# Latent attention of a hybrid transformer step: squares, sums and norms of the second half of the latent queries moved in among the first units

## The chip, the cores and the metric

The kernel runs on one core of one Trainium2 chip. The metric is the device time of one execution, in microseconds (us). TensorE multiplies matrices and transposes tiles, ScalarE applies functions, VectorE does elementwise work and reductions, GpSimd small work here, SyncE starts transfers. Each engine works through its own queue in the order in which the program gives it, and semaphores tell one engine that another has come far enough.

## The reference

One layer for 512 prompt rows and 64 sample rows that share all weights; the sample rows also see 128 cached rows. What matters here is the latent attention with its eight heads:

```python
q = (_rms(q_lat, w['g_q_lat']) @ w['w_uq']).reshape(b, s, H_A, QK_NOPE + QK_ROPE)
q_nope = _rms(q[..., :QK_NOPE], w['g_mla_qn'])
q_rope = _rope(_rms(q[..., QK_NOPE:], w['g_mla_qr']), pos)
...
sc = (jnp.einsum('bqhd,bkhd->bhqk', qn, k_nope)
      + jnp.einsum('bqhr,bkr->bhqk', qr, kr_all)).astype(jnp.float32) * MLA_SCALE
sc = jnp.where(_chunk_mask(qp, k_pos), sc, -jnp.inf)
pr = jax.nn.softmax(sc, axis=-1).astype(v_a.dtype)
return jnp.einsum('bhqk,bkhd->bqhd', pr, v_a)
```

Before it come a normalised input projection and a differential attention; after it a gated sum, an output projection, a router with 32 experts, and a gated per-layer embedding.

## The kernel before

The 576 rows are five tiles (`TILES`): four of 128 rows and one (`PT`, number 4) of 64. The projections are a list of items, in three phases: `first`, `latent`, `outp`. The latent phase holds `uk`, `uv` and `uq`; `uq`, the queries, comes in two halves of four heads each, and its second half is the last item of the phase, `last_uq`. An item of the kind "norm" goes through these steps for each tile: TensorE multiplies; ScalarE copies the product into `zs` (`copy_out`) and writes its squares into the one buffer `sq` (`squares`, L1597); VectorE sums them by heads (`sums_of`, L1807); GpSimd makes the inverse roots (`factors`, L2139 and L2142); VectorE scales, applies the gain and rotates (`normalise`, L1849 to L1821); TensorE turns the tile (`transposes`, L1298); VectorE copies the turned tile into `qT` (`copy_turned`, L1766).

`sq` is one buffer. So ScalarE squares a tile only when VectorE has summed the one before (`act.wait_ge(ss_done, ...)`), and VectorE sums only when ScalarE has squared.

The latent attention (`attention("a", 1)` on each engine) is 40 units, numbered n: 8 heads times 5 tiles in the order 0, 3, 4, 2, 1, which see 128, 512, 192, 384 and 256 keys. The engines run over a common step number n, each in its own order:

- TensorE: scores of unit n (L1410), the turning of the probabilities of unit n-4 (L1433), where n is in `TURN_AT` the turning of one `last_uq` tile (L1298), the product with the values for unit n-5 (L1449).
- ScalarE: the copy of the turned probabilities of unit n-4 (L1664, and L1668 with L1669), the exponentials of unit n (L1653).
- VectorE: the maxima of unit n (L1992), the reciprocal for unit n-1 (L2002), the gated output of unit n-5 (L2038), the merge of unit n-6 (L2021), and then `last_queries(n)`:

```python
if n in NORM_AT:
    normalise(last_uq, [NORM_AT[n]])
if n - 1 in TURN_AT:
    copy_turned(last_uq, [TURN_AT[n - 1]])
```

`NORM_AT` puts the normalising of tiles 0 to 4 at steps 2, 5, 8, 11, 14; `TURN_AT` puts TensorE's turning of them at steps 6, 9, 12, 15, 18, so that VectorE's copies into `qT` come at steps 7, 10, 13, 16, 19. The second half of the queries serves the heads 4 to 7, so the scores of unit 20 wait for the last of these copies.

Everything that is turned goes through two banks of `tp` in turns: a turning waits until the result of the last but one has been copied away. The turning of the probabilities of unit 4, on step 8, has the bank of the query tile that was turned on step 6. It therefore waits for VectorE's copy on step 7, and so with the steps 11, 14 and 17.

Before the change, `squares` and `sums_of` for `last_uq` stand in `run(latent)`, that is in front of the whole of `attention("a", 1)` in the queues of ScalarE and VectorE.

Of the kernel before, what the change touches and what calls it, by code (L numbers as in the profile page):

```python
# [29 lines left out]
TILES = PT + 1  # L30
# [65 lines left out]
def trunk(nc, a, o):  # L96
# [32 lines left out]
    LAG = {"b": 3, "a": 4}  # L129


    NORM_AT = {3 * t + 2: t for t in range(TILES)}
    TURN_AT = {3 * t + 6: t for t in range(TILES)}

    LAST_ORDER = [TILES - 1] + list(range(TILES - 1))
# [14 lines left out]
    last_uq = len(first) + len(latent) - 1  # L150
# [8 lines left out]
    with ExitStack() as ctx:  # L159
# [700 lines left out]
        for name, shape in (("lg", (TILES, 8)), ("m8", (TILES, 8)), ("le", (TILES, NE)), ("v8", (TILES, 8)),  # L860
# [5 lines left out]
            n = int(np.prod(shape))  # L866
# [667 lines left out]
        def _(act):  # L1534
# [51 lines left out]
                        at = (0 if c.name == "ga" else D) + 512 * c.half  # L1586
                        act.activation(gates[:, t, at:at + 512], src, ACT.Sigmoid, scale=scale).then_inc(z_copied, 1)

            def squares(i):
                c = items[i]  # L1590
                if c.kind != "norm":
                    return
                for t in range(c.tiles):
                    act.wait_ge(z_copied, units[(i, t)] + 1)
                    if y_norm[(i, t)] >= 1:
                        act.wait_ge(ss_done, y_norm[(i, t)])
                    act.activation(sq[:, 0:c.width], zs[:, t, 0:c.width], ACT.Square).then_inc(sq_done, 1)  # L1597

            def run(ph, halved=0):

                ids = list(phase_items(ph))
                for i in ids + [ids[-1] + 1]:
                    steps = items[i].kt // 2 if i in ids and items[i].split else 0
                    done = 4 if i == 0 else halved if i == ids[0] else 0
                    if steps > 0 >= done:
                        split_hi(i, 0)
                    if i - 1 in ids:
                        copy_out(i - 1)
                    if steps > 1 >= done:
                        split_hi(i, 1)  # L1610
                    if i - 1 in ids:
                        squares(i - 1)
                    for g in range(max(2, done), steps):
                        split_hi(i, g)
# [25 lines left out]
            def attention(ph, maps):  # L1640
                name = "attn_" + ph
                n_units = H * TILES

                def exps(n):
                    hd, t = unit(n)
                    rows, nk = ROWS[t], sum(r for _, r, _ in key_tiles(t))
                    act.wait_ge(nm_done[ph], n + 1)
                    if n >= prob_slots(ph):

                        act.wait_ge(t_done, tg[(name, n - prob_slots(ph), 0)] + 1)  # L1650
                    for c in range(maps):
                        b = score_bank(ph, n, c)
                        act.activation(probs(ph, n, c)[0:rows, 0:nk], acc[0:rows, b, 0:nk], ACT.Exp,  # L1653
                                       bias=negmax[0:rows, b:b + 1], accum_out=sums[0:rows, b:b + 1]
                                       ).then_inc(exp_done[ph], 1)

                def copy_turned(n):
                    hd, t = unit(n)
                    rows, bank = ROWS[t], tg[(name, n, 0)] % 2
                    act.wait_ge(t_done, tg[(name, n, 0)] + 1)  # L1660
                    if n >= 2:
                        act.wait_ge(pv_done[ph], n - 1)
                    if t < PT:
                        act.activation(prT[:, n % 2, 0:t + 1, :],  # L1664
                                       tp[:, bank, 0:(t + 1) * P].rearrange("p (k r) -> p k r", r=P),
                                       ACT.Copy).then_inc(pt_copied, 1)
                    else:
                        act.activation(prT[:, n % 2, 0, 0:rows], tp[:, bank, 0:rows], ACT.Copy)  # L1668
                        act.activation(prT[0:DEC, n % 2, 1, 0:rows], tp[0:DEC, bank, P:P + rows],  # L1669
                                       ACT.Copy).then_inc(pt_copied, 1)  # L1670

                def square_out(n):
                    hd, t = unit(n)
                    rows = ROWS[t]
                    act.wait_ge(pv_done[ph], n + 1)
                    if n:
                        act.wait_ge(sqo_done, n)
                    act.wait_ge(comb_done[ph], n + 1)
                    act.activation(sq[0:rows, 0:VB], acc[0:rows, 4 + n % 2, 0:VB], ACT.Square,
                                   scale=rsum[0:rows, 2 * (n % RSUM):2 * (n % RSUM) + 1], accum_out=ss_o[0:rows, t * H + hd:t * H + hd + 1]).then_inc(sqo_done, 1)  # L1680

                lag = LAG[ph]
                for n in range(n_units + lag + 1):
                    if lag <= n < n_units + lag:
                        copy_turned(n - lag)
                    if n > lag and ph == "b":
                        square_out(n - lag - 1)
                    if n < n_units:
                        exps(n)
                    if ph == "a" and n in SPLIT_OUT:  # L1690
                        split_hi(out0, SPLIT_OUT[n])

# [5 lines left out]
            run(latent)  # L1698

            act.wait_ge(t_done, tg[(start[id(latent)], TILES, 1)] + 1)  # L1700
            attention("a", 1)
            for t in TILE_ORDER:
                for s in range(2):
# [28 lines left out]
        def _(dve):  # L1732
# [56 lines left out]
                        for s in range(2):  # L1789
                            copy_group((i, t, s), kT[0:HD, 4 * s:4 * s + 4, k], HD, 4, ROWS[t] if t < TILES else P)  # L1790

            def sums_of(i):
                c = items[i]
                if c.kind != "norm":
                    return
                gs = groups(i)
                total = sum(g[1] for g in gs)
                m = normitems[i]
                if m >= 2:

                    old = list(normitems)[m - 2]
                    dve.wait_ge(rstd_done, y_norm[(old, items[old].tiles - 1)] + 1)
                for t in range(c.tiles):
                    dve.wait_ge(sq_done, y_norm[(i, t)] + 1)
                    at = t * total
                    for n, g in enumerate(gs):
                        ins = dve.tensor_reduce(ss_z[m % 2][:, at:at + g[1]], grouped(sq[:, :], g), AX.X, ALU.add)  # L1807
                        at += g[1]
                    ins.then_inc(ss_done, 1)
# [103 lines left out]
            def run(ph, halved=0):  # L1913
                ids = list(phase_items(ph))
                for i in ids + [ids[-1] + 1, ids[-1] + 2]:
                    done = 4 if i == 0 else halved if i == ids[0] else 0
                    steps = items[i].kt // 2 if i in ids and items[i].split else 0
                    spread = steps == 4 and i - 2 in ids and deferred(i - 2)
                    n = items[i - 1].tiles if i - 1 in ids and i - 1 != last_uq else 0
                    if steps > 0 >= done:  # L1920
                        split_lo(i, 0)
                    if i == 1:
                        first_extras()
                    if i - 2 in ids and not spread and i - 2 != last_uq:
                        copy_turned(i - 2)
                    if i - 1 in ids and items[i - 1].split:
                        add_low(i - 1)
                    if steps > 1 >= done:
                        split_lo(i, 1)
                    if spread:  # L1930
                        copy_turned(i - 2, DEFERRED[0])
                    if i - 1 in ids:
                        sums_of(i - 1)
                    if steps > 2 >= done:
                        split_lo(i, 2)
                    if spread:
                        copy_turned(i - 2, DEFERRED[1])
                    if n:
                        finish(i - 1, range(0, n // 2 + 1))
                    if steps > 3 >= done:  # L1940
                        split_lo(i, 3)
                    if spread:
                        copy_turned(i - 2, DEFERRED[2])
                    if n:
                        finish(i - 1, range(n // 2 + 1, n))
# [37 lines left out]
            def attention(ph, maps):  # L1983
# [58 lines left out]
                for n in range(n_units + lag + 1):  # L2042
                    if n < n_units:
                        maxima(n)
                    if 1 <= n <= n_units:
                        combine(n - 1)
                    if n > lag:
                        gate_out(n - lag - 1)
                        if ph == "a" and n > lag + 1:
                            merge(n - lag - 2)  # L2050
                    if ph == "a":
                        last_queries(n)
                        if n in SPLIT_OUT:
                            split_lo(out0, SPLIT_OUT[n])
# [205 lines left out]
```

## Time and profile before

| | |
|---|---|
| time, median of 3 runs | 1029.28 us (1028.88 to 1029.92) |
| the profiled execution's own time | 1027.83 us |
| span of the profiled execution | 1026.0 us |
| TensorE busy | 893.4 us, 87% |
| VectorE busy | 470.3 us, 46% |
| ScalarE busy | 358.1 us, 35% |
| GpSimd busy | 202.1 us, 20% |

The profiled execution's time is its span and 1.83 us around it; it lies 1.45 us under the median. Shares are means over stages with different limits. What a change in one stage is worth has to be read in that stage: here it runs from 490 us, where the last query product has been copied, to 571 us, where the last unit's values are done.

### The profile page before, as it was taken

The page shows a single profiled execution, that of the slowest core. Times are in us where ns is not written, and L with a number is a line of the kernel's source. Part 1 is how long each engine was busy: PE and PEld are TensorE (multiplying, and loading weights), DVE is VectorE, ACT ScalarE, POOL GpSimd, SP SyncE. Part 2 cuts the span into 40 slices and gives each one's busy share as a digit, 9 for nine tenths or more (in the row PEclk, how much of TensorE's full clock was granted, in tenths as well). Part 3 has the DMA queues.
Part 4 walks back from the last instruction along what each step waited for, and adds up shares of the span by engine and source line. Part 5 has one row for each costly group of instructions (what it writes and reads, how often), then busy time and mean ns, then how long its engine had stood idle before and what let it go on. Part 6 is the DMA issues. An engine that isn't in the chain of part 4 may idle for free.

```text
span 1026.0 us, 12639 instructions
## 1 busy us (share of the span) xinstructions
PE 893.4 (87%) x4357; PEld 608.9 (59%) x4357; DVE 470.3 (46%) x1127; ACT 358.1 (35%) x833; POOL 202.1 (20%) x305
## 2 busy tenths in 40 slices
PE   7899999999999799999679978729998777877898
PEld 6877878787878566555456757623332222223686
DVE  3364373737474499567677514441111112115552
ACT  3633443433342598642446312202111112114321
POOL 1232220403030144665300100001111011100000
PEclk9899999999999899999899989859999999999999
DMA  7334242322220511011211293398999999993411
GB/s 209 108 103 136 80 128 81 110 82 74 81 73 21 182 44 30 15 63 63 93 47 47 80 299 150 146 389 310 418 417 419 417 418 417 417 415 131 172 42 52
DMA packets 80084, 179.07 MB, mean 175 GB/s; under 512 B 16850, under 2 KB 32260, under 8 KB 80020
## 3 DMA queue, kind: packets, MB, share of 16 engines
q1 hardware_dynamic: 72596, 160.27, 43.4%
q0 software_dynamic: 7424, 17.98, 4.7%
q8 instruction: 36, 0.59, 0.2%
q14 instruction: 28, 0.23, 0.1%
HBM read 163.92 MB, written 21.64 MB: 181 GB/s over the span
## 4 chain that ended last, share of the span: by engine, by line
PE 31%; DMA 18%; DVE 5%; issue 2%; SPq 1%; ACT 1%; DVEq 0%; ACTq 0%; POOLq 0%
DMA raw_e<-in_w_ei 15%; PE acc L759 6%; PE acc L648 5%; PE acc L1346 5%; PE acc L1314 3%; PE acc L1449 2%; PE acc L664 2%; DMA raw<-in_w_out 2%; PE tp L1298 2%; PE acc L1410 1%; PE acc L731 1%; PE tp L1433 1%; PE acc L1509 1%; PE tp L637 1%; DMA xg<-hn_rows,src_row 1%
## 5 line engine op out<-in xcount | busy, mean ns | idle before, releaser
L1314 PE MATMUL acc<-whi,lhi 128*128 128x512 f32 (+2 forms) x432 | 171.8, 398 | 13.1 <-DVE wlo L1745 7.4
L1314 PE MATMUL acc<-wlo,lhi 128*128 128x512 f32 (+2 forms) x432 | 168.2, 389 | 0.0
L1314 PE MATMUL acc<-whi,llo 128*128 128x512 f32 (+2 forms) x432 | 167.9, 389 | 0.0
L648 PE MATMUL acc<-raw_e,xT 128*64 128x512 f32 x512 | 121.9, 608 | 32.6 <-DMA raw_e<-in_w_ei 31.6
L1550 ACT ACTIVATE whi<-raw,gcol 128x512 fp32r<-128x512 f32 (+2 forms) x96 | 61.5, 689 | 125.1 <-issue 115.2
L648 PEld LDWEIGHTS acc<-raw_e,xT 128*64 128x64 f32 x512 | 37.0, 138 | 113.6 <-issue 112.3
L1314 PEld LDWEIGHTS acc<-whi,lhi 128*128 128x128 f32 x432 | 83.1, 192 | 31.8 <-DVE wlo L1745 9.7
L1314 PEld LDWEIGHTS acc<-whi,llo 128*128 128x128 f32 x432 | 83.0, 192 | 16.8
L1314 PEld LDWEIGHTS acc<-wlo,lhi 128*128 128x128 f32 x432 | 83.3, 193 | 15.5
L1745 DVE SCALAR_TENSOR_TENSOR wlo<-raw,gcol,whi 128x512 fp32r<-128x512 f32 (+2 forms) x96 | 64.8, 717 | 51.3 <-ACT whi L1550 51.3
L2142 POOL TENSOR_TENSOR small<-small,neghalf 128x8 f32<-128x8 f32 (+2 forms) x46 | 68.9, 1497 | 3.8
L1022 DVE TENSOR_TENSOR gg<-acc,gg 128x256 f32<-128x256 f32 x16 | 6.8, 425 | 135.6 <-ACT gg L782 135.6
L664 PE MATMUL acc<-raw_e,gT 128*64 128x512 f32 x256 | 59.6, 600 | 9.0 <-ACT gT L786 7.6
L1449 PE MATMUL acc<-vh,prT 128*128 128x128 f32 (+2 forms) x384 | 63.4, 294 | 4.5 <-ACT prT L1664 2.5
L1653 ACT ACTIVATE pr<-acc,small 128x128 f32<-128x128 f32 (+4 forms) x120 | 59.6, 503 | 14.7 <-DVE small L1992 13.9
L1139 POOL DMA_INDIRECT y_rows<-zs,dst_row x16 | 16.0, 1002 | 213.4 <-DVE zs L1026 213.4
L1449 PEld LDWEIGHTS acc<-vh,prT 128*128 128x128 f32 (+2 forms) x384 | 49.7, 191 | 12.9 <-issue 7.7
L2112 POOL TENSOR_SCALAR small<-small 128x1 f32<-128x1 f32 x55 | 15.4, 279 | 202.2 <-ACT rt L1721 65.2
L759 PE MATMUL acc<-wp_hi,h_halves 128*128 128x512 f32 x160 | 52.5, 405 | 0.9 <-DVE h_halves L1089 0.9
L782 ACT ACTIVATE gg<-acc 128x256 f32<-128x256 f32 x16 | 6.1, 383 | 134.6 <-PE acc L648 134.6
L2139 POOL TENSOR_SCALAR small<-small 128x8 f32<-128x8 f32 (+2 forms) x61 | 14.6, 240 | 192.7 <-DVE small L1807 188.6
L1992 DVE TENSOR_REDUCE small<-acc 128x2 f32<-128x256 f32 (+9 forms) x80 | 48.5, 608 | 5.4 <-PE acc L1419 2.6
(254 smaller groups left out, 1460.5 us busy)
## 6 DMA issues: line engine op xcount, KB each, us to landing
raw_e<-in_w_ei SPq DMA_DIRECT2D x128, 512.0 KB, 15.8
raw_e<-in_w_eo SPq DMA_DIRECT2D x64, 512.0 KB, 16.5
raw<-in_w_in SPq DMA_DIRECT2D x40, 512.0 KB, 3.6
raw<-in_w_out SPq DMA_DIRECT2D x8, 512.0 KB, 7.6
wp_raw<-in_w_ple_gate SPq DMA_DIRECT2D x8, 512.0 KB, 11.4
raw_e<-y_rows SPq DMA_DIRECT2D x4, 1024.0 KB, 7.9
va_rows<-raw POOLq DMA_DIRECT2D x12, 256.0 KB, 3.1
vh<-va_rows SPq DMA_DIRECT2D x8, 384.0 KB, 3.4
```

The costliest lines, as they stand in the source:

```text
L648: mm = pe.matmul(acc[rows, 0, :], xT[:, 2 * c + k, rows], raw_e[:, slots[2 * c + b], 512 * k:512 * k + 512], start=(c == 0 and k == 0), st ...
L664: mm = pe.matmul(acc[rows, 2 + 2 * j + half, :], gT[:, c - 4, rows], raw_e[:, slots[2 * c + b], 512 * half:512 * half + 512], start=(c == ...
L759: mm = pe.matmul(acc[:, 2 * (u % 3) + half, :], h_half(x, u)[:, k, :], (wp_hi, wp_lo)[w][:, k, 512 * half:512 * half + 512], start=(k + x ...
L1298: last = pe.transpose(tp[0:cols, bank, j * P:j * P + rows], src, ident[0:rows, 0:rows])
L1314: mm = pe.matmul(bank, x[:, kk, rows], W[w], start=(kk == 0 and x is hi and w == 0), stop=(kk == c.kt - 1 and x is lo))
L1346: mm = pe.matmul(bank, L[:, k, t * P:t * P + P], W[:, k, c.col:c.col + c.width], start=(k == 0), stop=(k == c.kt - 1))
L1449: mm = pe.matmul(acc[0:ROWS[t], 4 + n % 2, 0:VB], prT[0:nk, n % 2, j, 0:ROWS[t]], vh[0:nk, hd % 2, slot, :], start=(j == 0), stop=(j == le ...
L1550: ins = act.activation(w_halves(i, g)[0][:, k, 0:c.width], raw[:, n % RAW, k, 0:c.width], ACT.Copy, scale=gcol[:, 2 * g + k:2 * g + k + 1])
L1653: act.activation(probs(ph, n, c)[0:rows, 0:nk], acc[0:rows, b, 0:nk], ACT.Exp, bias=negmax[0:rows, b:b + 1], accum_out=sums[0:rows, b:b + ...
L1745: ins = dve.scalar_tensor_tensor(w_halves(i, g)[1][:, k, 0:c.width], raw[:, n % RAW, k, 0:c.width], gcol[:, 2 * g + k:2 * g + k + 1], w_ha ...
L1992: dve.tensor_reduce(negmax[0:rows, b:b + maps], acc[0:rows, b:b + maps, 0:nk], AX.X, ALU.max, negate=True).then_inc(nm_done[ph], 1)
L2142: pool.tensor_tensor(r_z[m % 2][:, n], ss_z[m % 2][:, n], neghalf[:, 0:total], ALU.pow).then_inc(rstd_done, 1)
```

## The change

`squares` and `sums_of` can now be called for one tile. For `last_uq` they leave `run(latent)` and go into the attention's loop: on ScalarE the square of tile n stands behind the exponentials of unit n, for n from 0 to 4; on VectorE the sum of tile n-1 stands behind the maxima of unit n, for n from 1 to 5. `NORM_AT` moves by two steps: tiles 0 to 4 are normalised at steps 4, 7, 10, 13, 16. `TURN_AT` stays. One wait of ScalarE behind `run(latent)` is added, on the sums of the items before.

```diff
-    NORM_AT = {3 * t + 2: t for t in range(TILES)}
+    NORM_AT = {3 * t + 4: t for t in range(TILES)}
     TURN_AT = {3 * t + 6: t for t in range(TILES)}
...
-            def squares(i):
+            def squares(i, tiles=None):
...
-                for t in range(c.tiles):
+                for t in tiles or range(c.tiles):
                     act.wait_ge(z_copied, units[(i, t)] + 1)
                     if y_norm[(i, t)] >= 1:
                         act.wait_ge(ss_done, y_norm[(i, t)])
...
-                    if i - 1 in ids:
+                    if i - 1 in ids and i - 1 != last_uq:
                         squares(i - 1)
...
                     if n < n_units:
                         exps(n)
+                    if ph == "a" and n < TILES:
+                        squares(last_uq, [n])
...
             act.wait_ge(t_done, tg[(start[id(latent)], TILES, 1)] + 1)
+            act.wait_ge(ss_done, y_norm[(last_uq, 0)])
             attention("a", 1)
...
-            def sums_of(i):
+            def sums_of(i, tiles=None):
...
-                for t in range(c.tiles):
+                for t in tiles or range(c.tiles):
                     dve.wait_ge(sq_done, y_norm[(i, t)] + 1)
...
-                    if i - 1 in ids:
+                    if i - 1 in ids and i - 1 != last_uq:
                         sums_of(i - 1)
...
                     if n < n_units:
                         maxima(n)
+                    if ph == "a" and 1 <= n <= TILES:
+                        sums_of(last_uq, [n - 1])
                     if 1 <= n <= n_units:
                         combine(n - 1)
```

TensorE's rows are the same before and after. The lines below L1597 and L1807 have moved down by up to five in the changed file, so a line number names a slightly later line there.

ScalarE, from the last product's copy into `zs` on, before: five squares (L1597) in a row, then the exponentials (L1653) and the first copies of turned probabilities (L1664).

```order
L1581 ACTIVATE zs<-acc 128x384 x5
L1597 ACTIVATE sq<-zs 128x384 x5
L1653 ACTIVATE pr,small<-acc,small 128x128
L1653 ACTIVATE pr,small<-acc,small 128x512
L1653 ACTIVATE pr,small<-acc,small 64x192
L1653 ACTIVATE pr,small<-acc,small 128x384
L1664 ACTIVATE prT<-tp 128x128
```

The same place on ScalarE in the changed kernel.

```order
L1581 ACTIVATE zs<-acc 128x384 x5
L1653 ACTIVATE pr,small<-acc,small 128x128
L1597 ACTIVATE sq<-zs 128x384
L1653 ACTIVATE pr,small<-acc,small 128x512
L1597 ACTIVATE sq<-zs 128x384
L1653 ACTIVATE pr,small<-acc,small 64x192
L1597 ACTIVATE sq<-zs 128x384
L1653 ACTIVATE pr,small<-acc,small 128x384
L1597 ACTIVATE sq<-zs 128x384
L1664 ACTIVATE prT<-tp 128x128
```

The squares have spread among the exponentials; four of them now stand in front of the first copy of turned probabilities.

VectorE, steps 6 and 7 of the attention, before. Step 6 ends with the merge; step 7 is maxima, reciprocal, gated output (L2038), merge (L2021) and the copy of query tile 0 into `qT`; below the copy stands step 8 up to the normalising of tile 2 (L1849 and on).

```order
L1992 TENSOR_REDUCE small<-acc 64x1
L2002 RECIPROCAL small<-small 128x1
L2038 SCALAR_TENSOR_TENSOR gates<-acc,small,gates 64x128
L2021 SCALAR_TENSOR_TENSOR gates<-gates,small 128x128
L1766 COPY qT<-tp 96x4x128
L1992 TENSOR_REDUCE small<-acc 128x1
L2002 RECIPROCAL small<-small 64x1
L2038 SCALAR_TENSOR_TENSOR gates<-acc,small,gates 128x128
L2021 SCALAR_TENSOR_TENSOR gates<-gates,small 64x128
L1849 TENSOR_TENSOR zs<-zs,small 128x4x64
```

VectorE, step 7 in the changed kernel, up to the same copy (now L1769).

```order
L1995 TENSOR_REDUCE small<-acc 64x1
L2005 RECIPROCAL small<-small 128x1
L2041 SCALAR_TENSOR_TENSOR gates<-acc,small,gates 64x128
L2024 SCALAR_TENSOR_TENSOR gates<-gates,small 128x128
L1852 TENSOR_TENSOR zs<-zs,small 128x4x64
L1852 TENSOR_TENSOR zs<-zs,small 128x4x32
L1860 TENSOR_TENSOR zs<-zs,gvec 128x4x64
L1860 TENSOR_TENSOR zs<-zs,gvec 128x4x32
L1821 TENSOR_TENSOR rot<-zs,rope 128x128
L1822 TENSOR_TENSOR rot<-zs,rope 128x4x16
L1823 TENSOR_TENSOR rot<-zs,rope 128x4x16
L1824 TENSOR_TENSOR zs<-rot 128x4x32
```

The eight rows from L1852 to L1824 are the normalising of tile 1. They stood at step 5 and now stand at step 7, between the merge and the copy of tile 0, which comes next. It is the same at steps 10, 13 and 16, with tiles 2, 3 and 4 in front of the copies of tiles 1, 2 and 3.

## Rows read from the trace of the kernel before

**Rows 1.** The page: span, and TensorE's granted clock in 40 slices of the span.

```profile
span 1026.0 us, 12639 instructions
...
PEclk9899999999999899999899989859999999999999
```

**Rows 2.** Timeline, 484 to 512 us: start, length, engine, line, work, idle before it.

```profile
490.30 2.66 PE L1410 MATMUL acc<-kT,qT 128*128 128x128 f32 x8 [0.63 <-ACT zs L1581]
...
490.76 0.61 DVE L1807 TENSOR_REDUCE small<-sq 128x4 f32<-128x256 f32 x2 [0.63 <-ACT sq L1597]
...
495.81 0.61 DVE L1807 TENSOR_REDUCE small<-sq 128x4 f32<-128x256 f32 x2 [0.65 <-ACT sq L1597]
...
496.33 0.88 DVE L1992 TENSOR_REDUCE small<-acc 128x1 f32<-128x128 f32 x2
```

**Rows 3.** Busy time (x instructions) by stretch: PE, PEld, DVE, ACT, POOL; PEclk, DMA share, GB/s.

```profile
490.30:536.10 45.80, 33.73 (x169) 22.82 (x169) 33.44 (x123) 19.40 (x64) 10.26 (x15) 0.85 0.17 53
496.04:506.28 10.24, 7.26 (x23) 4.87 (x24) 8.17 (x32) 4.70 (x18) 6.20 (x9) 0.50 0.01 2
516.52:519.94 3.42, 3.42 (x14) 2.65 (x14) 1.58 (x7) 0.99 (x4) 0.00 (x0) 0.50 0.01 2
```

**Rows 4.** Waits, 490 to 536 us: total, times, longest.

```profile
PE tp L1433 <- DVE qT L1766: 5.0, 4, 2.0
...
PE acc L1410 <- ACT pr L1653: 4.3, 1, 4.3
...
PE acc L1449 <- ACT prT L1664: 1.8, 1, 1.8
```

**Rows 5.** Timeline of TensorE alone, 536 to 574 us.

```profile
536.11 0.49 PE L1410 MATMUL acc<-kT,qT 128*128 128x128 f32 x2 [1.03 <-DVE qT L1766]
...
537.09 1.02 PE L1410 MATMUL acc<-kT,qT 128*128 128x512 f32 x2
...
539.39 0.54 PE L1410 MATMUL acc<-kT,qT 128*64 128x192 f32 x2
...
541.06 0.91 PE L1410 MATMUL acc<-kT,qT 128*128 128x384 f32 x2
...
542.84 0.60 PE L1410 MATMUL acc<-kT,qT 128*128 128x256 f32 x2
```

**Rows 6.** Timeline, all engines: one normalising, then the copy of step 7.

```profile
502.83 0.62 DVE L1849 TENSOR_TENSOR zs<-zs,small 128x256 f32<-128x256 f32 x2
...
504.95 0.68 DVE L1992 TENSOR_REDUCE small<-acc 128x1 f32<-128x512 f32 x1
...
508.61 0.34 DVE L2038 SCALAR_TENSOR_TENSOR gates<-acc,small,gates 64x128 f32<-64x128 f32 x1 [0.73 <-PE acc L1449]
...
509.14 0.68 DVE L1766 COPY qT<-tp 96x512 f32<-96x512 f32 x1
...
509.96 0.41 PE L1433 MATMUL tp<-ident,pr 128*128 128x128 f32 x2 [0.54 <-DVE qT L1766]
```

**Rows 7.** Stretches, of one line's instructions: L1410, L1433, L1449, L1298 in turn.

```profile
552.32:559.80 7.48, 3.46 (x10) 1.40 (x11) 1.00 0.20 55
552.32:559.80 7.48, 2.13 (x12) 1.37 (x12) 1.00 0.20 55
552.32:559.80 7.48, 3.78 (x26) 2.92 (x24) 1.00 0.20 55
490.30:536.10 45.80, 3.49 (x20) 2.54 (x20) 0.85 0.17 53
```

**Rows 8.** Stretches around the second fall of the clock.

```profile
514.00:515.00 1.00, 0.21 (x1) 0.00 (x0) 1.00 (x7) 0.83 (x3) 0.00 (x0) 1.00 0.87 253
515.00:516.00 1.00, 0.00 (x0) 0.00 (x0) 1.00 (x3) 0.57 (x3) 0.00 (x0) 1.00 0.19 56
516.00:517.00 1.00, 0.77 (x4) 0.71 (x5) 0.75 (x3) 0.43 (x3) 0.00 (x0) 0.76 0.03 8
```

**Rows 9.** The chain that ended last, 571 to 600 us.

```profile
582.13 1.30 DVE llo L1759 x2
583.44 0.35 SPq L1265
...
597.84 7.70 DMA raw<-in_w_out
```

## The prediction

> **What bounds the kernel now.** I read the page first. TensorE's clock is high in nearly every slice; the reader is to see the dip in the twentieth slice, where the latent attention begins [rows 1]. Then the timeline of that place. TensorE has computed the scores of units 0 to 3 from 490.30 to 492.96 us. ScalarE and VectorE pass five squares and five sums back and forth, a pair each 1.26 us (490.76 to 495.81, four steps), and VectorE takes its first maxima at 496.33 [rows 2]. TensorE stands still for 4.3 us meanwhile [rows 4]. That is the pause which the change is about.
>
> The second thing to see is what the units look like after it. From 490.3 to 536.1, where the scores of unit 20 start, TensorE is busy for 33.7 of 45.8 us, so it idles for 12.1 us [rows 3]. The waits name all of it: 4.3 for the exponentials after the pause, 1.8 for the first turned probabilities, 5.0 in four waits for the copies of query tiles into `qT`, and 1.0 for the last copy [rows 4, 5]. Of the 45.8 us, 13.7 are at 1.2 GHz, half the clock: 10.24 us from 496.04, after the pause, and 3.42 us from 516.52 [rows 3]. Ahead of that second fall TensorE did 0.21 us of work in one us and none in the next [rows 8]: a wait of about 2 us, the longest of the four for a copy, came before it.
>
> From unit 20 on TensorE is the bound: five units take 7.48 us, with hardly a gap [rows 7]. So what the release of unit 20 gains or loses, the end of the attention does too. Behind that SyncE waits for the last merged half and issues its loads only then (583.44), and TensorE then waits 7.70 us for one of them [rows 9]. No work lies there that could take up a delay, or give one back. I carry the shift one to one to the end.
>
> **A ledger for the stretch.** The release of unit 20 = TensorE's work at full clock + its idle time + what half clock adds. The work: 20 scores, 16 turnings of probabilities, 15 products with values, 5 turnings of query tiles. In a stretch of five units at full clock L1410, L1433 and L1449 show 3.46, 2.13 and 3.78 us, together 9.37 in 7.48 us because they overlap; scaled by 0.80 they are 2.8, 1.7 and 3.0 [rows 7]. That gives 4 x 2.8 + 3.2 x 1.7 + 3 x 3.0 = 25.6. The query tiles show 3.49 us, scaled 2.8 [rows 7]. Total 28.4, a little too much, because some of the tiles ran at half clock. What half clock added before is then 33.7 - 28.4 = 5.3 us in 13.7 us, 0.39 for each us at half clock. The ledger before is 28.4 + 12.1 + 5.3 = 45.8.
>
> **What the change does to each idle term.**
> - The pause. VectorE takes its first maxima at about 490.7, which is 5.6 us earlier. The exponentials and squares follow at once. But on ScalarE four squares stand in front of the first copy of turned probabilities, and a pair of square and sum takes 1.26 us [rows 2]. First square at about 491.5, fourth at 495.4 (three pairs and a little for the exponentials), copy done at about 496.2. TensorE has scores 4 and 5 and two turnings to do after 492.96, and gets to the product with the values at about 494.0. It waits 2.2 us, where it waited 4.3 and 1.8 before. The five sums, 0.61 us each, are hidden in these waits.
> - Tile 0 is now normalised at step 4, behind the fourth sum. That sum ends at about 496.5; normalising takes 2.12 us (502.83 to 504.95 [rows 6]), so the tile is ready at 498.8. TensorE reaches its turning on step 6 at about 497.6. A new wait, 1.2 us.
> - The four copies. This is the term that decides. Before, at step 7 VectorE did gated output and merge (508.61 to 509.14), then the copy (0.68), and TensorE went on 0.14 later [rows 6]. Now 2.12 us of normalising stand between merge and copy. From the end of TensorE's product with the values to its next turning this is 0.53 + 2.12 + 0.68 + 0.14 = 3.47 us. TensorE fills of that only the scores of the next unit, for steps 8, 11, 14 and 17 the tiles with 384, 512, 256 and 192 keys: 0.91, 1.02, 0.60 and 0.54 [rows 5]. The waits are 2.56, 2.45, 2.87 and 2.93, together 10.8. The same sum without the 2.12 gives 0.4, 0.3, 0.8 and 0.8 for before; measured are 5.0 in total with a longest of 2.0 [rows 4], because a normalising one step later also held up the work that follows. The check bounds my 10.8: below by 5.0 (if the new place costs nothing over the old), above by 5.0 + 4 x 2.12 = 13.5. What is queued behind the copy on VectorE are the maxima of the next unit, for which ScalarE waits in turn, and behind TensorE's blocked turning stands the product whose output VectorE wants next. So neither can work ahead, and I take 10.8.
> - The last copy, on step 19, has no normalising in front. Its wait stays at 1.0.
>
> New idle: 2.2 + 1.2 + 10.8 + 1.0 = 15.2 us, 3.1 more than before. At full clock throughout, the release would come after 28.4 + 15.2 = 43.6 us, 2.2 us sooner than now.
>
> **The clock.** The pause of 4.3 us at the start is gone, and with it perhaps the long stretch of half clock. But a wait of about 2 us came before the second fall [rows 8], and four waits of 2.5 to 3.0 us, and one of 2.2 and another of 1.2 close together, are longer. I expect four falls from these five chances. Each lasts 3.42 us as the short one before did, and that one was full of work, 3.42 of 3.42 [rows 3]; at full clock this is half, so it adds 1.7. The bound below is 0.39 x 3.42 = 1.3. I take 1.7, since behind a wait TensorE has a turning, a product and scores ready. Four falls: 6.8 us. The release comes after 43.6 + 6.8 = 50.4 us, **4.6 us later** than before. Against the profiled execution (1026.0 of span, 1027.83 in all) that is 1032.4; against the median, 1.45 above it, **1033.9 us**.
>
> Here the Trainium skill can be weighed ("TensorE: Matmul & The Clock Gate", section "HAM oscillation — how this bites in real kernels"). It describes a loop with a wait in each round, in which every round starts at the low clock again, so the cost of warming up is paid once for each wait and not once in all. By that all five chances would be falls, and the sum 8.5 - 2.2 = 6.3 us slower. The same section's rule of thumb warns only of gaps that are longer than those I forecast; by it there would be no fall, and the kernel would be 2.2 us faster. The trace speaks for the first reading: it has a fall behind a gap of 2 us [rows 8].
>
> **The rivals.**
> - *Faster: the clock holds.* With no fall the sum is -2.2 us, 1027.1; if the copies' waits are also shorter (each 0.5 less), 1025.1. For it: the other three waits for copies, 3.0 us together, were followed by no fall [rows 4]. Against it: the gap and the fall at 516 [rows 8]. It decides at about one fall: with one the change is worth -0.5 us. 0.20.
> - *No change.* One or two falls (-0.5 and +1.2 us), that is 1028.8 to 1030.5; or the release moves and a later stage takes it up, against which stands that nothing there has slack [rows 9]. 0.17.
> - *Slower by much.* The first wait is long enough to bring the 10.24 us of half clock, as the old pause did (+0.39 x 10.24 = 4.0 instead of 1.7), and all four copies are followed by falls: -2.2 + 4.0 + 6.8 = +8.6, 1037.9. Most of that is also to be had if the copies' waits are at their upper bound, 2.7 us more. 0.13.
> - *My forecast*, three to five falls: +2.9 to +6.3, 1032.2 to 1035.6. 0.50.
> - The change doing nothing is no rival: its rows have moved, and the old pause cannot be there with exponentials ahead of the squares.
>
> **How the numbers follow.** The median of this kernel can be told from no change at about 0.2%, 2.06 us, that is below 1027.2 and above 1031.3. The first rival holds 0.20 faster, the second 0.17 same, the others 0.63 slower. The range reaches to the first rival's value on one side, a little beyond the forecast of the third on the other: 1026.8 to 1038.5.
>
> **What the changed profile would show.** Right: the first maxima near 490.7, no idle TensorE between 493 and 497 longer than 2.5 us; four waits of TensorE's L1433 for the copies (now L1769) with 10 to 11 us in total; three or more stretches at 0.50 between 496 and 541 us, mostly short; scores of unit 20 near 541; five units in 7.48 us after that. Wrong in a step: waits of L1433 for the copy near 5 us would mean that the place of the normalising costs nothing; a clock at 1.00 behind waits of 2.5 to 3 us would overturn the term on which the sign rests; an attention that ends late with the end of the kernel unmoved would mean there was slack behind it.

## The result, and the profile after

| | before | changed |
|---|---|---|
| median | 1028.84 us (8 runs, 1026.49 to 1031.78) | 1034.37 us (8 runs, 1032.31 to 1042.0) |
| profiled execution, its own time | 1027.83 us | 1035.05 us |
| span | 1026.0 us | 1033.2 us |

The ratio is 1.0065, with a 95% interval of 1.0045 to 1.0085: the changed kernel is slower by 4.6 to 8.7 us. The two medians differ by 5.5 us. Forecast were 4.6 us more.

TensorE's timeline of the changed kernel, 486 to 545 us: start, length, work, and in brackets the idle time before it and what ended it. Shown are the first scores and the rows with a wait.

```profile
489.83 3.09 PE L1410 MATMUL acc<-kT,qT 128*128 128x128 f32 x10 [0.63 <-ACT zs L1581]
...
496.01 0.49 PE L1449 MATMUL acc<-vh,prT 128*128 128x128 f32 x2 [2.31 <-ACT prT L1664]
...
498.77 1.09 PE L1298 MATMUL tp<-ident,zs 128*96 128x128 f32 x4 [0.53 <-DVE zs L1824]
...
507.64 0.66 PE L1433 MATMUL tp<-ident,pr 128*128 128x128 f32 x2 [2.66 <-DVE qT L1769]
...
515.87 0.30 PE L1433 MATMUL tp<-ident,pr 64*128 64x64 f32 x2 [2.65 <-DVE qT L1769]
...
526.12 0.30 PE L1433 MATMUL tp<-ident,pr 128*128 128x128 f32 x1 [3.07 <-DVE qT L1769]
...
535.58 0.87 PE L1433 MATMUL tp<-ident,pr 128*128 128x128 f32 x3 [3.04 <-DVE qT L1769]
...
543.57 0.49 PE L1410 MATMUL acc<-kT,qT 128*128 128x128 f32 x2 [1.03 <-DVE qT L1769]
```

The pause of 4.3 us is gone, and with it the wait of 1.8 us behind it [rows 4]; in place of both TensorE waits once, for 2.31 us, in front of the first product with the values. The four waits for a copy are 2.66, 2.65, 3.07 and 3.04 us, 11.4 in total where 5.0 were before [rows 4]. The scores of unit 20 start 53.74 us after the first scores, before 45.81.

VectorE's timeline at step 7: the merge, the first row of the normalising of tile 1, the copy of tile 0.

```profile
504.44 0.33 DVE L2024 SCALAR_TENSOR_TENSOR gates<-gates,small 128x128 f32<-128x128 f32 x1
504.70 0.61 DVE L1852 TENSOR_TENSOR zs<-zs,small 128x256 f32<-128x256 f32 x2
...
506.81 0.68 DVE L1769 COPY qT<-tp 96x512 f32<-96x512 f32 x1
```

From 504.70 to 506.81, for 2.11 us, the copy that TensorE waits for stands behind a normalising that nobody waits for yet; before, the copy followed the merge at once [rows 6].

Stretches of the changed kernel: length, busy time (x instructions) of PE, PEld, DVE, ACT and POOL, granted clock, DMA share, GB/s. The first is from the first scores to those of unit 20, the others are its spells of half clock.

```profile
489.83:543.57 53.74, 38.44 (x169) 25.53 (x170) 33.83 (x123) 19.20 (x64) 10.49 (x15) 0.78 0.14 46
...
496.87:503.70 6.83, 6.30 (x23) 3.79 (x21) 4.47 (x19) 2.62 (x10) 6.07 (x10) 0.51 0.01 2
506.99:510.40 3.41, 2.76 (x11) 2.50 (x12) 1.63 (x5) 0.95 (x3) 0.00 (x0) 0.50 0.00 0
517.22:520.64 3.42, 3.42 (x14) 2.12 (x13) 1.03 (x4) 0.88 (x3) 0.00 (x0) 0.50 0.00 0
527.46:530.88 3.42, 3.42 (x12) 1.75 (x9) 1.26 (x6) 0.95 (x3) 0.00 (x0) 0.50 0.39 115
534.30:541.12 6.82, 5.54 (x19) 3.82 (x20) 2.65 (x10) 1.83 (x6) 0.00 (x0) 0.50 0.01 2
```

That is five spells, one at each of the five waits longer than 2 us (two of them begin while TensorE still waits), and 23.9 us at half clock where 13.7 were before [rows 3]. Busy for 38.44 of 53.74 us, TensorE idles for 15.3 us, 3.2 more than before. VectorE's busy time is the same to within 0.4 us (33.83 against 33.44 [rows 3]): nothing was added to its work, it only stands in another order.

The chain that ended last, in the changed kernel.

```profile
590.91 0.35 SPq L1265
...
604.66 6.94 DMA raw<-in_w_out
```

SyncE's first late load comes at 590.91 instead of 583.44 [rows 9], 7.5 us later, just as the scores of unit 20 come 7.5 us later (543.57 against 536.11). The span is 7.2 us longer. Nothing behind the attention took up the delay. From the scores of unit 20 to the end of the last product with the values it is 35.3 us in this trace, in that of before, and in those of all ten experiments below.

### The profile page after: what moved, and what is told of

Read it like the earlier page. It is cut to its first block, busy times and chain, and to the rows that moved or that the text cites. A ratio compares the mean times of both kernels' runs of the same rounds, so it can differ in the third digit from the quotient of the medians.

```text
span 1033.2 us, 12643 instructions
## 1 busy us (share of the span) xinstructions
PE 899.4 (87%) x4357; PEld 610.9 (59%) x4357; DVE 470.5 (46%) x1127; ACT 358.1 (35%) x833; POOL 203.2 (20%) x305
## 4 chain that ended last, share of the span: by engine, by line
PE 33%; DMA 16%; DVE 5%; SPq 1%; issue 1%; ACT 1%; DVEq 0%; POOLq 0%; ACTq 0%
DMA raw_e<-in_w_ei 14%; PE acc L648 6%; PE acc L759 6%; PE acc L1346 5%; PE acc L1314 3%; PE acc L1449 3%; PE acc L664 2%; PE tp L1298 2%; PE acc L1410 2%; DMA raw<-in_w_out 2%; PE acc L731 1%; PE tp L1433 1%; PE tp L637 1%; PE acc L1509 1%; DMA xg<-hn_rows,src_row 1%
## 5 line engine op out<-in xcount | busy, mean ns | idle before, releaser
L1449 PE MATMUL acc<-vh,prT 128*128 128x128 f32 (+2 forms) x384 | 65.2, 299 | 4.2 <-ACT prT L1664 3.0
L1653 ACT ACTIVATE pr<-acc,small 128x128 f32<-128x128 f32 (+4 forms) x120 | 59.6, 503 | 8.6 <-DVE small L1995 7.4
L1449 PEld LDWEIGHTS acc<-vh,prT 128*128 128x128 f32 (+2 forms) x384 | 51.0, 196 | 13.7 <-issue 6.4
L1995 DVE TENSOR_REDUCE small<-acc 128x2 f32<-128x256 f32 (+9 forms) x80 | 48.6, 608 | 10.8 <-PE acc L1410 5.8
## 6 DMA issues: line engine op xcount, KB each, us to landing
wp_raw<-in_w_ple_gate SPq DMA_DIRECT2D x8, 512.0 KB, 11.4
```

The costliest lines, as they stand in the source:

```text
L1449: mm = pe.matmul(acc[0:ROWS[t], 4 + n % 2, 0:VB], prT[0:nk, n % 2, j, 0:ROWS[t]], vh[0:nk, hd % 2, slot, :], start=(j == 0), stop=(j == le ...
L1995: dve.tensor_reduce(negmax[0:rows, b:b + maps], acc[0:rows, b:b + maps, 0:nk], AX.X, ALU.max, negate=True).then_inc(nm_done[ph], 1)
```

## The experiments

All are timed against the kernel before on the same chip. "Release" is the time from the first scores to those of unit 20 in the profiled execution; "half clock" is the time at 0.50 in that stretch, added up from the granted clock; "copy waits" is the total of TensorE's L1433 waiting for the four copies of query tiles. The ratios rest on 5 to 12 runs of each experiment. The other three columns come from one execution each, and the half clock at one and the same wait differs between executions (see experiments 8 and 9), so a us or two of release between two rows proves little by itself.

| kernel | release | copy waits | half clock | ratio to before, interval |
|---|---|---|---|---|
| before | 45.8 | 5.0 | 13.7 | 1 |
| changed | 53.7 | 11.4 | 23.9 | 1.0065 (1.0045 to 1.0085) |
| 1 copy first | 39.1 | 3.0 | 3.4 | 0.9937 (0.9916 to 0.9958) |
| 2 waits filled | 46.8 | 4.0 | 6.8 | 1.0007 (0.9993 to 1.0021) |
| 3 norms only | 52.9 | 11.4 | 17.1 | 1.0089 (1.0067 to 1.0111) |
| 4 squares only | 41.5 | 5.2 | 3.4 | 0.9970 (0.9953 to 0.9987) |
| 5 squares spread | 37.0 | 3.5 | 0 | 0.9917 (0.9896 to 0.9937) |
| 6 first gap filled | 39.4 | 3.0 | 3.4 | 0.9940 (0.9921 to 0.9959) |
| 7 pause filled | 45.3 | 5.0 | 6.8 | 1.0017 (1.0000 to 1.0034) |
| 8 one late copy | 42.9 | 4.9 | 6.8 | 0.9987 (0.9968 to 1.0006) |
| 9 one late copy, filled | 41.5 | 3.4 | 3.4 | 0.9945 (0.9931 to 0.9960) |
| 10 squares in front, copy first | 41.0 | 2.9 | 6.8 | 0.9942 (0.9928 to 0.9957) |

**1. The copy ahead of the normalising.** The changed kernel with two statements of `last_queries` exchanged.

```diff
-                if n in NORM_AT:
-                    normalise(last_uq, [NORM_AT[n]])
                 if n - 1 in TURN_AT:
                     copy_turned(last_uq, [TURN_AT[n - 1]])
+                if n in NORM_AT:
+                    normalise(last_uq, [NORM_AT[n]])
```

> The changed kernel, with the copy of the turned query tile put ahead of the normalising on VectorE at steps 7, 10, 13 and 16. Theory A (the normalising in front of the copy is what costs, through TensorE's blocked turning): the four waits of L1433 for the copy shrink from 11.4 us to 1 to 4 us, at most two falls of the clock are left, and the scores of unit 20 start 11 to 14 us sooner than in the changed kernel; time 1020 to 1024 us, below the kernel before by 5 us or more. Theory B (the squares and sums between the units are what costs): the time stays at 1032 to 1036 us. Theory C (VectorE has simply more to do ahead of unit 20, wherever it stands): 1029 to 1034 us.

Waits of TensorE: total, times, longest.

```profile
PE tp L1433 <- DVE qT L1769: 3.0, 4, 1.0
...
PE acc L1449 <- ACT prT L1664: 2.3, 1, 2.3
```

The stretch from the first scores to unit 20.

```profile
489.64:528.71 39.07, 30.55 (x169) 20.67 (x170) 32.94 (x123) 19.27 (x64) 10.48 (x15) 0.96 0.20 63
```

As theory A had it: the copy waits drop from 11.4 to 3.0 us, four of the five spells of half clock are gone, the release comes 14.7 us sooner (11 to 14 were expected). The ratio lies at 0.9937, so that the exchange of two statements turns the change from a loss of 6.7 us into a gain of 6.5. Theory B falls with it, since the squares and sums still stand between the units. Theory C falls too: VectorE works through the same 123 instructions ahead of unit 20.

**2. The waits filled.** The changed kernel; TensorE repeats the scores of the units whose turn it is just before each blocked turning.

```diff
+    FILL = {8: 3, 11: 2, 14: 5, 17: 5}
...
-                        mm = pe.matmul(acc[0:ROWS[t], score_bank(ph, n, 0), 0:nk], qT[:, hd, q],
-                                       kT[:, hd, k0:k0 + nk], start=True, stop=True)
+                        for _ in range(1 + FILL.get(n, 0)):
+                            mm = pe.matmul(acc[0:ROWS[t], score_bank(ph, n, 0), 0:nk], qT[:, hd, q],
+                                           kT[:, hd, k0:k0 + nk], start=True, stop=True)
```

> The changed kernel, in which TensorE repeats the scores of units 8, 11, 14 and 17 three, two, five and five more times into the same bank, 1.9 to 2.4 us of work that fits into the four waits for the copy. The stalls of the other engines stay; only TensorE is no longer idle in them. Theory A1 (most of the loss is the half clock that follows the idle waits): the short waits for the copy sum to 1 to 4 us, the falls behind them vanish (one may stay, behind the wait for the first turned probabilities), and the time falls by 5 to 8 us, to 1026 to 1029 us. Theory A2 (the clock is incidental, the stall itself is the loss): no fall in time, 1033 to 1037 us.

The stretch up to unit 20.

```profile
491.79:538.55 46.76, 38.83 (x199) 26.31 (x200) 33.67 (x123) 19.30 (x64) 10.49 (x15) 0.93 0.16 53
```

The four spells behind the copies are gone, the one at the start stays (6.8 us). More work for TensorE makes the release come 7.0 us sooner, and the time falls by about 6 us, to that of the kernel before. The first blocked turning starts 17.8 us after the first scores in both kernels (507.64 less 489.83, and 509.63 less 491.79), so its copy comes no sooner; the later ones do, because TensorE runs at full clock between the waits. So of the 14.7 us between the changed kernel and the copy first, 7.0 go with the half clock behind the idle waits, and 7.7 stay with the blocked order itself (and 3.4 us more of half clock at the start). The measured time of 1032.15 us lies above the 1026 to 1029 expected, because the kernel before took 1031.93 on that chip; the ratio is what was expected.

**3. Only the norms moved.** The kernel before with `NORM_AT = {3 * t + 4: ...}`.

> The kernel before with only the normalising moved two steps later; squares and sums stay in front of the attention. Theory A: the pause of 4.3 us stays and the four waits of 2.5 to 3 us for the copy come in addition, with their falls: 1034 to 1038 us, no faster than the changed kernel. Theory B (squares and sums between units cost): as before, 1028 to 1030 us.

Waits of TensorE.

```profile
PE tp L1433 <- DVE qT L1766: 11.4, 4, 3.1
...
PE acc L1410 <- ACT pr L1653: 4.3, 1, 4.3
```

Both waits, as expected: the pause of before and the copy waits of the changed kernel. It is 0.9% slower than before. The median of 1039.85 us lies above the 1034 to 1038 expected, in part because the kernel before took 3.1 us longer on that chip; by the ratio it is 1038. Theory B is excluded a second time, as no square has moved here.

One part of the expectation missed: not every copy wait had its fall. The second turning that is held up, and the stretch from it to the end of the next wait:

```profile
520.27 0.30 PE L1433 MATMUL tp<-ident,pr 64*128 64x64 f32 x2 [2.65 <-DVE qT L1766]
```

```profile
520.27:529.00 8.73, 5.66 (x35) 3.96 (x36) 6.05 (x22) 2.92 (x10) 0.00 (x0) 1.00 0.00 1
```

A wait of 2.65 us, and the granted clock is 1.00 behind it. The other three were each followed by 3.4 us of half clock.

**4. Only the squares moved.** The changed kernel with `NORM_AT = {3 * t + 2: ...}`.

> The changed kernel with the normalising back at steps 2, 5, 8, 11 and 14; squares and sums stay between the units. Theory A: the waits for the copy are as in the kernel before (about 5 us), the pause shrinks to 2 to 2.5 us, and the time is 1 to 4 us under that of before: 1025 to 1028 us. Theory B: most of the loss stays, 1032 to 1035 us.

Waits of TensorE, then VectorE's timeline at the first normalising, on step 2.

```profile
PE tp L1433 <- DVE qT L1769: 5.2, 4, 2.0
PE acc L1449 <- ACT prT L1664: 5.2, 1, 5.2
```

```profile
496.52 0.63 DVE L1852 TENSOR_TENSOR zs<-zs,small 128x256 f32<-128x256 f32 x2 [0.91 <-POOL small L2147]
...
498.65 0.55 DVE L1995 TENSOR_REDUCE small<-acc 128x1 f32<-128x384 f32 x1
```

The copy waits are those of before. A part of the expectation missed: TensorE's pause did not shrink to 2 to 2.5 us. It is one wait of 5.2 us, because on VectorE the first normalising, which waits 0.91 us for GpSimd's roots and takes 2.13 us, stands in front of the maxima of unit 3, and ScalarE's first copy of turned probabilities stands behind the exponentials of that unit. In time it is 0.3% faster, within the expectation.

**5. The squares further apart.** Kernel 1 with one more table.

```diff
+    SQUARE_AT = {2 * t: t for t in range(TILES)}
...
-                    if ph == "a" and n < TILES:
-                        squares(last_uq, [n])
+                    if ph == "a" and n in SQUARE_AT:
+                        squares(last_uq, [SQUARE_AT[n]])
...
-                    if ph == "a" and 1 <= n <= TILES:
-                        sums_of(last_uq, [n - 1])
+                    if ph == "a" and n - 1 in SQUARE_AT:
+                        sums_of(last_uq, [SQUARE_AT[n - 1]])
```

> The kernel with the copy first, with the squares further apart: on ScalarE behind the exponentials of units 0, 2, 4, 6 and 8, the sums one step later, so that two squares and not four stand in front of the first copy of turned probabilities. Theory A: TensorE's first wait for turned probabilities shrinks from 2.3 us to under 1.2 us, the fall behind it may vanish too, and the scores of unit 20 come 1 to 3 us sooner than with the copy first alone (39.1 us after the first scores): 1020 to 1023 us. Rival: the wait only moves to the next place on the same chain, and the time is that of the copy first, within 1 us.

TensorE's wait for the first turned probabilities.

```profile
PE acc L1450 <- ACT prT L1665: 0.8, 1, 0.8
```

The stretch up to unit 20.

```profile
492.78:529.81 37.03, 29.29 (x170) 19.52 (x170) 32.78 (x123) 18.98 (x64) 10.59 (x15) 1.00 0.20 67
```

The first wait is 0.8 us instead of 2.3, there is no half clock at all in the stretch, and the release comes 2.0 us sooner than in kernel 1. This is the fastest version, 0.83% faster than before; its interval overlaps that of kernel 1. It also gives the one clean measure of TensorE's work in the stretch, 29.3 us at full clock.

**6. The first gap filled.** Kernel 1 with `FILL = {5: 8}`, eight more scores of unit 5.

> The kernel with the copy first, in which TensorE repeats the scores of unit 5 eight times into the same bank, about 1.8 us of work in its first wait of 2.3 us. Theory A1 (half clock follows idle time and costs by itself): the one spell of half clock (498.5 to 501.8) is gone, and unit 20 is released 1 to 2 us sooner than without; time 1021 to 1023.5 us. Theory A2 (the spell lies in time that TensorE waits anyway): same time as with the copy first, 1023 to 1025 us.

The same wait.

```profile
PE acc L1451 <- ACT prT L1666: 0.5, 1, 0.5
```

The wait is filled up to 0.5 us, and yet a spell of 3.4 us at half clock came, from 501.0 us on, and the time is that of kernel 1. The 1 to 2 us that theory A1 expected did not come, but the run doesn't decide between A1 and A2, as the spell that the filling should remove was there.

**7. The pause of before filled.** The kernel before with `FILL = {3: 5}`.

> The kernel before, in which TensorE repeats the scores of unit 3 five times, about 3.7 us of work in its pause of 4.3 us; squares and sums stay in front, no other engine's order changes. Theory A1: the first spell of half clock (10.24 us before) vanishes or shortens to one of 3.4 us; unit 20 is released 2.5 to 4.5 us sooner (41.3 to 43.3 us after the first scores, 45.8 before), time 2 to 4.5 us under the kernel before. Theory A2: same as before, within 1 us.

Waits of TensorE, then stretches (the whole one, and the filled pause).

```profile
PE acc L1451 <- ACT prT L1666: 2.7, 1, 2.7
...
PE acc L1412 <- ACT pr L1655: 1.0, 1, 1.0
```

```profile
491.29:536.57 45.28, 35.43 (x179) 23.53 (x179) 33.40 (x123) 19.39 (x64) 10.26 (x15) 0.92 0.16 54
493.00:497.20 4.20, 4.17 (x13) 2.20 (x12) 2.25 (x8) 1.57 (x3) 3.79 (x5) 1.00 0.74 282
```

TensorE is busy in the pause and at full clock to 503 us; half clock falls from 13.7 to 6.8 us. Theory A1 expected 2.5 to 4.5 us for that, and got 0.5 in the release and nothing in time (1.0017, interval from 1.0000). What TensorE gained it spent in the wait for the first turned probabilities. This is the first product with the values, before and in kernel 7:

```profile
501.73 0.80 PE L1449 MATMUL acc<-vh,prT 128*128 128x128 f32 x2 [1.80 <-ACT prT L1664]
```

```profile
502.72 0.49 PE L1451 MATMUL acc<-vh,prT 128*128 128x128 f32 x2 [2.73 <-ACT prT L1666]
```

It starts 11.43 us after the first scores in both. VectorE and ScalarE set the pace up to there, and the half clock ahead of it cost nothing.

**8 and 9. One blocked copy, empty and filled.** Kernel 1, with the old order at step 10 alone; and the same with `FILL = {11: 2}`.

```diff
+                late = n == 10
+                if n in NORM_AT and late:
+                    normalise(last_uq, [NORM_AT[n]])
                 if n - 1 in TURN_AT:
                     copy_turned(last_uq, [TURN_AT[n - 1]])
-                if n in NORM_AT:
+                if n in NORM_AT and not late:
                     normalise(last_uq, [NORM_AT[n]])
```

> The kernel with the copy first at steps 7, 13 and 16, and the normalising in front of the copy at step 10 alone. Theory A (each blocked copy has its own price of 2.0 us more idle time and about 1.7 us for the fall behind it): 2 to 4 us slower than with the copy first, 1025 to 1028 us, with one wait of L1433 near 2.6 us. Rival (one such stall is taken up by the others' waits): within 1 us of the copy first.

> The kernel with the one blocked copy at step 10, in which TensorE repeats the scores of unit 11 twice into the same bank, 1.9 us of work in the one wait of 2.7 us. Theory A1: the long spell of half clock at 514 to 520 us goes, unit 20 is released 41 to 41.5 us after the first scores (42.9 without the filling, 39.1 with no blocked copy), and the time lies 1 to 2.5 us over the kernel with the copy first, ratio to before 0.994 to 0.997. Theory A2: nothing is won back, as with the filled pause; ratio as without the filling, 0.998 to 1.000.

Stretches of kernel 8: up to unit 20, and behind its one wait of 2.66 us, which ended at 512.52.

```profile
491.17:534.05 42.88, 32.37 (x169) 21.51 (x170) 33.10 (x123) 19.18 (x64) 10.43 (x15) 0.92 0.18 57
515.00:520.00 5.00, 5.00 (x18) 3.24 (x17) 1.22 (x4) 1.39 (x5) 0.00 (x0) 0.50 0.00 0
```

The same of kernel 9, where the remaining wait ended at 513.39.

```profile
490.46:531.92 41.46, 32.54 (x173) 21.45 (x174) 33.07 (x123) 19.27 (x64) 10.45 (x15) 0.96 0.18 58
513.00:519.00 6.00, 5.61 (x35) 3.96 (x35) 3.41 (x13) 2.89 (x10) 0.00 (x0) 1.00 0.00 0
```

One blocked copy moves the release by 3.8 us (39.1 to 42.9), of which 2.0 are more idle time and 1.8 are longer work; 2.4 are left when the wait is filled, 1.4 go. In time the blocked copy costs 0.5% (0.9937 to 0.9987) and the filling wins back 0.42%; kernels 1 and 9 were timed on other chips than kernel 8, each against the kernel before on its own. Of the expectations, the 41 to 41.5 us of release and the ratio of 0.994 to 0.997 held for kernel 9, and for kernel 8 so did the 2 to 4 us if they are read as a shift of the release. In time the copy cost 5.1 us by the ratios, and 1030.15 us were measured where 1025 to 1028 were expected: a miss. The rival, that the other waits take it up, falls.

The 1.4 us are not a clean price of the clock, because the half clock differs at another place too. Kernels 1, 2, 8, 9 and the changed one all have the same wait of 2.31 us for the first turned probabilities. It was followed by 3.4, 6.8, 0, 3.4 and 6.8 us at half clock, though TensorE does the same work in all five up to there. Kernel 8 up to its fall:

```profile
491.17:514.00 22.83, 15.64 (x86) 10.04 (x87) 18.70 (x71) 11.79 (x39) 10.43 (x15) 1.00 0.27 89
```

So how much half clock follows a wait changes from one execution to the next. Without the filling the twelve runs spread over 9.9 us (1023.20 to 1033.11), with it the five over 1.6 (1025.48 to 1027.03). The kernel before spread over 6.5 us on the first of these chips and 4.2 on the second, so the filling cannot be credited with all of that. Over the twelve runs TensorE's mean granted clock was 0.961 in the shortest and 0.952 in the longest.

**10. Squares in front, copy first.** The kernel before with the new `NORM_AT` and the exchange of kernel 1.

> The kernel before with the normalising two steps later and the copy ahead of it; squares and sums stay in front. Theory A (the order of copy and normalising decides, and the squares' place is worth about what the pause shrinks by, some 3 us): four waits for the copy of 3 to 4 us in total as in the kernel with the copy first, the pause of 4.3 us back, release 41 to 43 us after the first scores, ratio 0.996 to 0.999; so most of the difference between it and the normalising alone moved (1.0089) is the order. Rival (moving the squares was what made the copy first fast): ratio 1.000 or above.

Waits of TensorE.

```profile
PE acc L1410 <- ACT pr L1653: 4.3, 1, 4.3
...
PE tp L1433 <- DVE qT L1766: 2.9, 4, 1.0
```

It keeps the whole pause and is faster than before by 0.58%, a little more than the 0.1 to 0.4% expected. The copy waits are 2.1 us shorter than before, and the wait of 1.8 us for the first turned probabilities is gone, since no normalising stands in front of the maxima of unit 3 any more. So the place of the normalising already cost time in the kernel before. Against kernel 3 the exchange alone is worth 1.5% (1.0089 to 0.9942). Against kernel 1 the squares' place is worth 2.0 us of release and nothing that the times can tell (0.9942 and 0.9937).

## Why the prediction came out

*The stage and what follows it.* Right: the shift of the release passed to the end of the kernel, 7.5 us at unit 20, 7.5 at SyncE's loads, 7.2 in the span. In the experiments too, what the ratio makes of 1028.8 us and what the release does go together within 2.5 us in each case.

*The pause.* Right in size (2.31 us left, 2.2 forecast). The new wait for tile 0 was 0.53 instead of 1.2 us: the clock had fallen ahead of it, so TensorE arrived later. In kernels 1 and 8, where TensorE came to it at full clock, it is 1.15.

*The four copies.* Right, and the term on which the sign rests: 11.4 us, 10.8 forecast, each of the four within 0.2 us. Kernels 1, 3 and 10 show that it is the order of the normalising and the copy and not the squares: wherever the copy goes first the waits are about 3 us, wherever the normalising does they are 11.4. All idle time together was 15.3 us, 15.2 forecast; the 0.6 us too few at the copies and the 0.7 too many at tile 0 cancel.

*The clock.* Right in sign, short in size. The forecast had four falls of 3.42 us that add 6.8; there were five, two of them twice as long, and they added 38.44 - 29.3 = 9.1 us. The forecast took 13.7 us of half clock at 0.50 us each; there were 23.9 us at 0.38, so one error was in part made good by the other. TensorE's work at full clock was 29.3 us (kernel 5) and not 28.4, which the forecast had called a little too much; so before the half clock added 4.4 and not 5.3. The change in this term was +4.7 us, where the forecast had +1.5; with 3.2 more of idle time that makes the 7.9 us of the profiled execution. The interval of the shift is 4.6 to 8.7 us, so the forecast of 4.6 stands at its near edge. That 1033.9 us lies within 0.5 of the measured 1034.37 is in part luck: the forecast started from a median before of 1029.28, and 8 runs gave 1028.84. Luck is also in the number of falls, since the waits of kernels 3 and 8 show that a fall can stay away behind a wait of 2.3 to 2.7 us.

*A price that was not uniform.* The ledger treated each us at half clock as worth the same. Kernel 2 gives 0.41 us for one (7.0 us for 17.1), kernels 8 and 9 give 0.42 (1.4 for 3.4, with the reservation made there), kernel 7 gives 0.08 (0.5 for 6.8). Each of these compares two single executions. The ledger's sum is right either way, but what it calls added work can come out of idle time. This is also why the half clock behind the old pause was no gain to be had.

*A fall behind every wait.* The changed kernel has a spell at each of its five waits of 2.3 to 3.1 us, kernel 3 behind three of its four copy waits, and kernel 8 behind its copy wait but not behind the one of 2.31 us. In the loop that the Trainium skill describes ("TensorE: Matmul & The Clock Gate", section "HAM oscillation — how this bites in real kernels") the wait makes every single round start cold. The changed kernel agrees, kernels 3 and 8 only in part. The same section's rule of thumb warns only of longer gaps. The traces do not bear it out as a safe bound, since waits of 2.3 to 3.1 us were followed by half clock in most cases.

## What to carry to other kernels

When work is moved from in front of a pipelined loop into it, look at what it now stands in front of on its engine: a copy that frees a buffer for the engine that sets the pace comes first, and work whose result is wanted only a step later comes behind it. The pause that is seen in a profile isn't the gain that is had by removing it; here 4.3 us of pause were worth some 2 us of release and nothing that the times can tell (kernels 10 and 1), and the place of a copy was worth 12 to 15 us of release (kernels 3 and 10, the changed one and 1). Where TensorE must wait, price the wait with the half clock that may follow, and check by filling it with repeated work whether that half clock costs anything: in the loop it cost some 0.4 us for each us, behind the pause almost nothing.

## What the runs showed of the hardware

A single wait of 2.66 us was followed by 6.8 us at half clock (kernel 8); in the changed kernel three waits of 2.65 to 3.07 us were followed by 3.4 us of it, and those of 2.31 and 3.04 us by 6.8. In kernel 3 a wait of 2.65 us was followed by none, in kernel 8 a wait of 2.31 us by none, and in kernel 4 a pause of 5.2 us by 3.4 and a wait of 2.0 us by none, where in the kernel before a wait of 2.0 us was followed by 3.4. In kernel 6 the clock fell although no wait near it was longer than 1.2 us, and in kernel 5, with waits of the same size, it held. Adding matmuls that compute nothing new made a kernel 0.6% faster (kernel 2 against the changed one: 1.0007 and 1.0065).
